# Last expert block added by 0/1 matrices on TensorE, row gathers added into the residual rows by the transfers themselves

## The chip, the cores and the metric

One core of a Trainium2 chip runs the whole program. Its five engines (PE is TensorE, DVE VectorE, ACT ScalarE, POOL GpSimd, SP SyncE) run their own instruction lists and wait on semaphores; 16 DMA engines move data between the device memory (DRAM) and the on-chip memory (SBUF). TensorE writes to PSUM, which has 8 banks. The metric is the device time of one execution in microseconds (us), the median of several runs; lower is better.

## What is computed

One layer of a diffusion backbone: mixing heads, an output projection into the residual stream, then a mixture of experts and a last RMSNorm. The change concerns the end of it. Each of 1024 tokens has 1024 features (fp32) and goes to two of 32 SwiGLU experts:

```
wts = pg_sel * top_p / sum(top_p)                    # two weights a token
h   = silu(xe @ w_gate[e]) * (xe @ w_up[e])          # one block of 128 rows
yb  = h @ w_down[e]
y   = zeros.at[slot_tok].add(yb * slot_w)            # each token: the sum of two rows
x   = x + g2 * y                                     # gated residual
out = rms_norm(x, final_norm_g)
```

## The kernel before

**Routing (Block `b5`).** The router's scores are turned into a place for each of the 2048 (token, expert) pairs: `slf1`, `slf2` (float) and `slot1`, `slot2` (integer) hold, for token t*128+p, the row of its two expert results in the DRAM tensor `y_dram` (in the trace `expert_out`). From these DVE builds 0/1 matrices (L2459), PE multiplies them into a table of which token sits in which row of a block (L2521), and ACT copies the table out (L2334 to L2338). The block ends with a barrier of all engines. SP issues the first 5 expert weights inside it (`EARLY6`), from L2276, 2 MB each.

**Expert steps (Block `b6`).** 19 blocks of 128 rows with a fixed order (`ORDER6`), then a loop over overflow blocks, which runs once here, so 20 steps. SP streams the weights of the experts in a fixed order (`order6`) into a ring of 9 slots of 2 MB, and waits for the step that last read a slot before it fills it again. POOL gathers the 128 token rows of a step from DRAM (L2615), PE transposes them (L2771), multiplies by gate and up (L2781), ACT and DVE form the hidden rows, PE transposes those (L2826) and multiplies by down (L2781 again). DVE scales the result into `ye` (L2722) and ACT stores `ye` into `y_dram` (L2665), where it waits for nothing but `ye`; that is the `result` of a step, made one step later. The first step's start waits for the token gather, and for DVE's load of the gate rows (`gate2`, issued by ACT at L2675).

**The end.** When all 20 stores have landed (L2630), POOL issues 16 row gathers (L2634): for each of the 8 token tiles t, `y1[:, t]` by `slot1` and `y2[:, t]` by `slot2`, 512 KB each. The three rows x1 + y1 + y2 are added in one of three ways: tiles 0, 2, 4 on PE, by multiplying with the identity into PSUM (L2850, `PE_SUMS`); tiles 5, 6 partly on POOL (L2638); the others by two additions on DVE (L2748, L2750). Then ACT squares and sums (L2692) and takes the root (L2694), DVE takes the reciprocal (L2760) and multiplies rows, reciprocal and `gainF` (L2762), and SP stores the tile (L2600). The tiles go in the order `LAST7` = 1, 0, 3, 2, 5, 4, 7, 6. An fp32 product of 128x512 is one call in the program and two instructions in the trace.

Of the kernel before, what the change touches and what calls it, by code (L numbers as in the profile page):

```python
# [84 lines left out]
def trunk(nc, x, c, ctx_in, c_ctx, mod_w, mod_b, norm1_g, norm2_g, w_in,  # L85
# [5 lines left out]
    with ctx:  # L91
        live = []

        def sem(name):
            live.append(nc.alloc_semaphore(name))
            return live[-1]
# [13 lines left out]
        def at(kb, *dims, dt=F32):  # L110

            n = 1
            for d in dims:
                n *= d
            o = int(kb * 256)
            v = arena[:, o:o + n] if o < CUT else small[:, o - CUT:o - CUT + n]
            if dt != F32:
                v = v.bitcast(dt)
            if len(dims) == 2:
                v = v.rearrange("p (a b) -> p a b", a=dims[0])  # L120
            elif len(dims) == 3:
# [57 lines left out]
        xn_dram = nc.dram_tensor("normed_rows", (L, D), F32).ap()  # L179
        y_dram = nc.dram_tensor("expert_out", (NX * P, D), F32).ap()  # L180
        gate_dram = nc.dram_tensor("gate_rows", (2, D), F32).ap()
# [760 lines left out]
        @b2.sync  # L942
        def _(sp):
            sp.dma_start(wpw, conv_pw_w.rearrange("a (k p) n -> p (a k) n", p=P)).then_inc(s2_pw, 16)
            sp.wait_ge(s2_zrow, 1)
            sp.dma_start(y_dram.rearrange("(p b) (a n) -> p (b a) n", p=P, n=256),
                         zrow.unsqueeze(1).broadcast_to([P, NX * D // 256, 256])).then_inc(s2_fill, 16)
            sp.wait_ge(s2_pw, 16)
            sp.wait_ge(s2_fill, 16)
# [1265 lines left out]
        blk_edge, lane_row, tok_col = at(184.25, NB + 1), at(181, P), at(185, NT, 1)  # L2215
        blk_no, lane = at(185.125, 2, NT), at(185.25, 2, NT)

        fifth = ExitStack()
# [9 lines left out]
        s5_gt, s5_rk, s5_hot, s5_exf, s5_ranked, s5_place = sems5("gt rk hot exf ranked place")  # L2228
        s5_xn, s5_lane, s5_tab, s5_table = sems5("xn lane tab table")

# [26 lines left out]
        for piece in order6:  # L2257
# [7 lines left out]
        assert all(held[slot] == (kind, last_rank if kind != "D" else next_rank) for kind, (slot, _) in LOOP_SLOT.items())  # L2265
        final_slot = min((i for i in range(NR) if i not in [slot for slot, _ in LOOP_SLOT.values()]),
                         key=lambda i: released(held[i]))
# [52 lines left out]
        def _(act):  # L2320
# [16 lines left out]
            b = NB + first_row(NS - 1) // P  # L2337
            nc.scalar.activation(loop_w[:, 0:1], psum[:, 4, b:b + 1], ACT.Copy).then_inc(s5_table, 1)  # L2338

        @b5.vector  # L2340
        def _(dve):
# [101 lines left out]
            for sel, sf, slot in ((sel1, slf1, slot1), (sel2, slf2, slot2)):  # L2443
                chain(e.tensor_tensor(sel, sel, pos, ALU.mult))
                chain(e.tensor_reduce(sf, sel, AX.X, ALU.add))
                e.tensor_copy(slot, sf).then_inc(s5_slot, 1)

# [21 lines left out]
            e.tensor_copy(loop_e[0:1, 1:2], exf[0:1, loop_rank:loop_rank + 1])  # L2469
            e.tensor_scalar(loop_n[0:1], bend[0:1, NE - 1:NE], 1.0, None, ALU.add).then_inc(s5_loop, 1)  # L2470

        @b5.tensor
        def _(pe):
# [66 lines left out]

        y1, y2 = at(0, NT, D), at(32, NT, D)
        gainF = at(101, D)
        sq7 = at(113, D)
        yo = at(117, NT, D)
        POOL_SUMS = (5, 6)
        PE_SUMS = {0: 0, 2: 2, 4: 6}
        LAST7 = (1, 0, 3, 2, 5, 4, 7, 6)

        def x2(t):

            if t in PE_SUMS:
                return psum[:, PE_SUMS[t]:PE_SUMS[t] + 2, :].rearrange("p a n -> p (a n)")
            return x1[:, t]

        rows_mark, stores_mark = at(194, 1), at(194.125, 1)
        s7_y = [sem(f"s7_y{t}") for t in range(NT)]
        s7_row, s7_sum, s7_pair, s7_pe, s7_x2, s7_ssq, s7_std, s7_rstd, s7_out, s7_st = (
            sem("s7_" + n) for n in "row sum pair pe x2 ssq std rstd out st".split())

# [14 lines left out]
        def _(sp):  # L2574
# [22 lines left out]
            sp.dma_start(gainF, final_norm_g.partition_broadcast(P)).then_inc(s7_row, 16)  # L2597
            for n, t in enumerate(LAST7):
                sp.wait_ge(s7_out, n + 1)
                sp.dma_start(out[0, t * P:(t + 1) * P, :], yo[:, t]).then_inc(s7_st, 16)  # L2600
# [3 lines left out]
        def _(pool):  # L2604
# [27 lines left out]
            for t in range(NT):  # L2632
                for dst, slot in ((y1, slot1), (y2, slot2)):
                    nc.gpsimd.indirect_dma_start(dst[:, t], None, y_dram[:, :],  # L2634
                                                 bass.IndirectOffsetOnAxis(ap=slot[:, t:t + 1], axis=0)).then_inc(s7_y[t], 16)
            for i, t in enumerate(POOL_SUMS):
                pool.wait_ge(s7_y[t], 32)
                nc.gpsimd.tensor_tensor(y1[:, t], y1[:, t], y2[:, t], ALU.add).then_inc(s7_pair, 1)  # L2638

        @b6.scalar  # L2640
        def _(act):
# [38 lines left out]
            with act.Fori(0, n) as i:  # L2680
                step(i + NS)
            result(n + (NS - 1))

            adds = [t for t in LAST7 if t not in PE_SUMS]
            for n, t in enumerate(LAST7):
                if t in PE_SUMS:
                    act.wait_ge(s7_pe, list(PE_SUMS).index(t) + 1)
                else:
                    act.wait_ge(s7_x2, adds.index(t) + 1)
                if n:  # L2690
                    act.wait_ge(s7_ssq, n)
                nc.scalar.activation(sq7, x2(t), ACT.Square, accum_out=ssq[:, t:t + 1]).then_inc(s7_ssq, 1)  # L2692
                act.wait_ge(s7_ssq, n + 1)
                nc.scalar.activation(rstd[:, t:t + 1], ssq[:, t:t + 1], ACT.Sqrt, bias=epst, scale=1.0 / D).then_inc(s7_std, 1)  # L2694

        @b6.vector
        def _(dve):
# [41 lines left out]

            def rows_added(t):  # L2740

                if t in POOL_SUMS:
                    dve.wait_ge(s7_pair, POOL_SUMS.index(t) + 1)
                    nc.vector.tensor_tensor(x1[:, t], x1[:, t], y1[:, t], ALU.add).then_inc(s7_x2, 1)  # L2744
                    return
                dve.wait_ge(s7_y[t], 32)
                sums = [u for u in LAST7 if u not in POOL_SUMS and u not in PE_SUMS]
                nc.vector.tensor_tensor(x1[:, t], x1[:, t], y1[:, t], ALU.add).then_inc(s7_sum, 1)  # L2748
                dve.wait_ge(s7_sum, sums.index(t) + 1)
                nc.vector.tensor_tensor(x1[:, t], x1[:, t], y2[:, t], ALU.add).then_inc(s7_x2, 1)  # L2750

            for n in range(NT + 1):
                if n < NT and LAST7[n] not in PE_SUMS:
                    rows_added(LAST7[n])
                if n:
                    u = LAST7[n - 1]
                    if n == 1:
                        dve.wait_ge(s7_row, 16)
                    dve.wait_ge(s7_std, n)
                    nc.vector.reciprocal(rstd[:, u:u + 1], rstd[:, u:u + 1]).then_inc(s7_rstd, 1)  # L2760
                    dve.wait_ge(s7_rstd, n)
                    nc.vector.scalar_tensor_tensor(yo[:, u], x2(u), rstd[:, u:u + 1], gainF, ALU.mult, ALU.mult  # L2762
                                                   ).then_inc(s7_out, 1)

        @b6.tensor
        def _(pe):
# [79 lines left out]

            def residual(t, rows, first, last_):
                for hh in range(2):
                    c = slice(512 * hh, 512 * hh + 512)
                    last = nc.tensor.matmul(psum[:, PE_SUMS[t] + hh, :], ident, rows[:, t, c], start=first, stop=last_)  # L2850
                return last

            pe.wait_ge(s6_xA, n + (NS + 1))
# [3 lines left out]
            pe.wait_ge(s6_hT, n + NS)  # L2857
            for t in PE_SUMS:
                residual(t, x1, True, False)
            for t in PE_SUMS:  # L2860
                pe.wait_ge(s7_y[t], 32)
                residual(t, y1, False, False)
                residual(t, y2, False, True).then_inc(s7_pe, 1)

# [26 lines left out]
```

## Time and profile before

| | us |
|---|---|
| median of 3 runs (lowest, highest) | 1627.36 (1626.61, 1629.15) |
| profiled execution, its own time | 1625.35 |
| its span, first to last instruction | 1623.2 |
| PE busy | 1398.3 (86%) |
| DVE, ACT, POOL busy | 718.0, 373.7, 399.2 |
| weights of the experts issued | from 1030.12 on |
| all engines released into the expert steps | 1049.99 |
| `ye` of the last step stored, issued | 1580.95 |
| first row gather issued | 1584.02 |
| last row scaled, ended | 1620.12 |

The times within an execution are counted from its first instruction. A profile page names engines, lines and tiles: `arena` and `small` are the two large SBUF tensors, so that most tiles have one of these names. "Landing" is the time from the issue of a transfer to the last byte's arrival.

### The profile page before, as it was taken

Reading aid. Unit: us, or ns where it says so; the run is one execution under the profiler, and the core shown is the slowest. Engines: PE = TensorE matmul, PEld = TensorE weight load, DVE = VectorE, ACT = ScalarE, POOL = GpSimd, SP = SyncE. Lnnn points to the kernel's source line nnn. Section 1 sums busy time; section 2 is a strip of 40 time slices with the busy share of each in tenths; the row PEclk is TensorE's granted clock in tenths of the full one; section 3 lists DMA queues with packets and bytes.
Section 4 is the critical chain, followed back from the end, with each engine's and each line's share of the span. In section 5 each row is a group of like instructions: output and inputs, shape, how many; then the busy total and the mean of one; then the engine's idle time right before and its main releaser. Section 6 shows DMA issues by size and latency. Waiting matters only on the chain. (4 is left out here: it accounts for less than half of the span.)

```text
span 1623.2 us, 23414 instructions
## 1 busy us (share of the span) xinstructions
PE 1398.3 (86%) x9492; PEld 738.1 (45%) x9492; DVE 718.0 (44%) x1085; ACT 373.7 (23%) x742; POOL 399.2 (25%) x437
## 2 busy tenths in 40 slices
PE   5899999998999897669979997369799999986993
PEld 3334557465454453435879644223244334322341
DVE  3168675754556654871947654701011111100115
ACT  5101102123444444612532122011011101100103
POOL 0100002342656765742548200000000000000005
PEclk9899999999999998889988999579999999988997
DMA  9734200005950000128012403599999999999948
GB/s 356 272 130 156 91 0 0 1 1 190 349 193 1 0 1 10 40 85 101 11 34 81 170 1 113 247 420 427 427 426 414 420 428 426 428 427 427 423 181 315
DMA packets 110127, 333.75 MB, mean 206 GB/s; under 512 B 41756, under 2 KB 74811, under 8 KB 94658
## 3 DMA queue, kind: packets, MB, share of 16 engines
q1 hardware_dynamic: 91124, 297.14, 46.9%
q0 software_dynamic: 5968, 21.50, 3.4%
q10 hardware_dynamic: 12928, 13.63, 2.8%
q8 instruction: 75, 1.23, 0.3%
q14 instruction: 32, 0.25, 0.1%
HBM read 277.98 MB, written 54.27 MB: 205 GB/s over the span
## 5 line engine op out<-in xcount | busy, mean ns | idle before, releaser
L2781 PE MATMUL psum<-arena 128*32 128x512 f32 (+2 forms) x2448 | 437.5, 618 | 46.3 <-DMA arena<-in_expert_w_up 19.0
L2781 PEld LDWEIGHTS psum<-arena 128*32 128x32 f32 (+2 forms) x2448 | 150.5, 129 | 303.8 <-issue 300.2
L963 POOL TENSOR_TENSOR arena<-arena 128x512 f32<-128x512 f32 x112 | 145.3, 1319 | 89.5 <-DVE arena L981 66.1
L868 PE MATMUL psum<-arena 128*128 128x512 f32 (+1 forms) x416 | 166.5, 557 | 0.0
L2711 DVE TENSOR_TENSOR arena<-arena,psum 128x512 f32<-128x512 f32 x20 | 13.8, 688 | 311.1 <-PE psum L2781 311.1
L2615 POOL DMA_INDIRECT arena<-normed_rows,arena x21 | 19.8, 945 | 503.5 <-PE psum L2771 446.4
L415 DVE TENSOR_REDUCE q_hl<-psum 128x1 fp32r<-128x1280 f32 x64 | 94.6, 1478 | 72.2 <-PE psum L407 72.2
L868 PEld LDWEIGHTS psum<-arena 128*128 128x128 f32 x416 | 79.0, 193 | 87.1 <-issue 79.4
L1030 ACT ACTIVATE arena<-psum 128x512 f32<-128x512 f32 x160 | 86.7, 598 | 78.6 <-PE psum L1077 78.5
L875 PE MATMUL psum<-arena 128*128 128x512 f32 (+1 forms) x256 | 85.4, 489 | 0.0
L2722 DVE SCALAR_TENSOR_TENSOR small<-psum,small,arena 128x512 f32<-128x512 f32 x40 | 28.2, 747 | 124.7 <-PE psum L2781 124.7
L362 DVE SCALAR_TENSOR_TENSOR arena<-arena,small 128x1024 f32<-128x1024 f32 x60 | 77.0, 1284 | 1.9
L1087 PE MATMUL psum<-arena 128*64 128x512 f32 x320 | 76.9, 602 | 0.0
L2646 ACT ACTIVATE arena<-psum,small 128x128 f32<-128x128 f32 x84 | 31.6, 456 | 188.1 <-PE psum L2771 188.1
L2133 PE MATMUL psum<-arena 128*128 128x512 f32 x160 | 70.5, 593 | 1.7 <-ACT arena L1988 0.8
L407 PE MATMUL psum<-kTh,qT 128*128 128x512 f32 (+1 forms) x192 | 53.4, 386 | 18.7 <-DVE q_hl L415 18.7
L1075 PE MATMUL psum<-qT,kTh 128*128 128x512 f32 x160 | 66.1, 413 | 3.7 <-DMA arena<-in_conv_pw_w 3.7
L1077 PE MATMUL psum<-qTm,kTl 128*128 128x512 f32 x160 | 63.8, 398 | 0.0
L875 PEld LDWEIGHTS psum<-arena 128*128 128x128 f32 x256 | 48.1, 191 | 34.0 <-issue 30.9
L1815 PE MATMUL psum<-arena 64*64 64x64 f32 x1600 | 55.3, 223 | 9.2 <-ACT arena L1516 4.8
L1815 PEld LDWEIGHTS psum<-arena 64*64 64x64 f32 x1600 | 51.5, 138 | 12.8 <-ACT arena L1516 7.8
L407 PEld LDWEIGHTS psum<-kTh,qT 128*128 128x128 f32 x192 | 31.7, 188 | 53.0 <-DVE q_hl L415 34.3
(403 smaller groups left out, 1866.5 us busy)
## 6 DMA issues: line engine op xcount, KB each, us to landing
arena<-in_expert_w_gate SPq DMA_DIRECT2D x32, 2048.0 KB, 29.5
arena<-in_expert_w_up SPq DMA_DIRECT2D x32, 2048.0 KB, 25.9
arena<-in_expert_w_down SPq DMA_DIRECT2D x32, 2048.0 KB, 27.9
expert_out<-small SPq DMA_DIRECT2D x1, 28672.0 KB, 87.1
arena<-in_mod_w SPq DMA_DIRECT2D x24, 1024.0 KB, 5.5
expert_out<-small ACTq DMA_DIRECT2D x20, 512.0 KB, 10.2
arena<-in_w_in SPq DMA_DIRECT2D x2, 3072.0 KB, 11.7
arena<-in_x SPq DMA_DIRECT2D x8, 512.0 KB, 14.0
```

What stands on the lines that cost most here:

```text
L362: ins = nc.vector.scalar_tensor_tensor(cacc[:, m, :], cvg[:, m, j:j + L], dwT[:, m, j:j + 1], cacc[:, m, :], ALU.mult, ALU.add)
L407: last = nc.tensor.matmul(psum[:, ch, 0:w], qT2[n % 4][:, t * P:(t + 1) * P], kTh[:, n % QH // 4, o:o + w], start=True, stop=True)
L415: nc.vector.tensor_reduce(q_hl[n % 4][:, t, 64:65], psum[:, 0:3, :].rearrange("p a n -> p (a n)")[:, 0:TOK], AX.X, ALU.max, negate=True).t ...
L868: last = nc.tensor.matmul(b[:, 0:nt], w[:, k, i * P:(i + 1) * P], hT[:, k, t0:t0 + nt], **flags)
L875: last = nc.tensor.matmul(b[:, 0:m], hT[:, k, a * P:(a + 1) * P], w3[:, k, c0:c0 + m], **flags)
L963: nc.gpsimd.tensor_tensor(acc[:, p % 2, b], acc[:, p % 2, b], pT[:, order2(p, j, b) % 8], ALU.add).then_inc(s2_add, 1)
L1030: nc.scalar.activation(pT[:, g % 8, :], psum[:, 4 + g % 3, :], ACT.Exp).then_inc(s2_exp, 1)
L1075: nc.tensor.matmul(psum[:, 4 + g % 3, :], kTh[:, n % QH // 4, keys], qT2[n % 4], start=True, stop=False)
L1087: last = nc.tensor.matmul(psum[64 * b:64 * b + 64, 7, :], kvtok[:, j, 128 + 64 * v:192 + 64 * v], pT[:, order2(p, j, b) % 8], start=j == 0 ...
L1815: last = nc.tensor.matmul(psum[r, b + c_, a * HD:(a + 1) * HD], lhs[r, a], rhs[r, a], start=True, stop=True)
L2133: last = nc.tensor.matmul(psum[:, 4 + n % 4, :], mix[k][:, t * P:(t + 1) * P], wo[k][:, hh * 512:(hh + 1) * 512], start=k == 0, stop=k == ...
L2781: last = nc.tensor.matmul(psum[c:c + m, bank, :], lhs[:, k, c:c + m], w.rearrange("p (k f) -> p k f", k=n)[:, k, cols], start=k == 0, stop ...
```

## The change

`y1`, `y2` and the three ways of adding them are gone. The 16 row gathers now have the residual rows `x1[:, t]` as destination and `compute_op=ALU.add`: the transfer itself adds the rows that it fetches to those that are there. First the 8 of `slot1`, then the 8 of `slot2`, of which each waits for the first of its tile.

The result of the last step (the loop's last block) is no longer stored, and the gathers wait for one store less. Rows of that block are pointed at a block of zeros that is added to the end of `y_dram` (NX + 1 blocks). Routing makes for each token tile a 0/1 matrix `last_hot` (which lane of the last block belongs to which token), PE transposes the 8 of them, ACT copies them to SBUF (`last_hotT`). At the end PE multiplies `last_hotT[t]` with `ye`, still in SBUF, into two PSUM banks. For tiles 1, 3, 5, 6 (`PE_SUMS`) PE adds `x1` by the identity on top, and ACT and DVE read the sum from PSUM; for tiles 0, 2, 4, 7 DVE adds the PSUM banks to `x1`. The tiles go in the order 0 to 7, over four pairs of banks.

```
-        y_dram = nc.dram_tensor("expert_out", (NX * P, D), F32).ap()
+        y_dram = nc.dram_tensor("expert_out", ((NX + 1) * P, D), F32).ap()
...
+            act.wait_ge(s5_lhT, 1)
+            for t0, n, b in ((0, 4, 5), (4, 2, 7), (6, 2, 7)):
...
+                last = nc.scalar.activation(dst, psum[:, b, o:o + n * P], ACT.Copy)
+            last.then_inc(s5_lhv, 1)
...
-                e.tensor_copy(slot, sf).then_inc(s5_slot, 1)
...
+            chain(e.tensor_scalar(last_row, bend[:, NE - 1:NE], float(P), float(LOOP_ROW), ALU.mult, ALU.add))
+            e.tensor_tensor(last_lane, slf1, slf2, ALU.max)
+            for n, sf in enumerate((slf1, slf2)):
+                last = e.tensor_scalar(in_last[:, n], sf, last_row[:, 0:1], None, ALU.is_ge)
+            chain(last)
+            e.tensor_scalar(last_lane, last_lane, last_row[:, 0:1], None, ALU.subtract).then_inc(s5_final, 1)
+            for n, sf in enumerate((slf1, slf2)):
+                last = e.tensor_scalar(lane[:, n], sf, -1.0, float(NX * P), ALU.mult, ALU.add)
+            chain(last)
+            chain(e.tensor_tensor(lane, lane, in_last, ALU.mult))
+            dve.wait_ge(s5_final, 1)
+            e.tensor_tensor(last_hot, last_lane.unsqueeze(2).broadcast_to([P, NT, P]),
+                            lane_row.unsqueeze(1).broadcast_to([P, NT, P]), ALU.is_equal).then_inc(s5_lh, 1)
+            for n, (sf, slot) in enumerate(((slf1, slot1), (slf2, slot2))):
+                e.tensor_tensor(slot, sf, lane[:, n], ALU.add).then_inc(s5_slot, 1)
...
+            pe.wait_ge(s5_lh, 1)
+            for t in range(NT):
+                last = nc.tensor.transpose(psum[:, 5 + t // 4 * 2, t % 4 * P:(t % 4 + 1) * P], last_hot[:, t], ident)
+            last.then_inc(s5_lhT, 1)
...
-            pool.wait_ge(s6_yst, (n + NS) * 16)
+            pool.wait_ge(s6_yst, (n + (NS - 1)) * 16)
+            pool.wait_ge(s5_slot, 2)
...
+            for n, slot in enumerate((slot1, slot2)):
+                for t in range(NT):
+                    if n:
+                        pool.wait_ge(s7_y[t], 16)
+                    nc.gpsimd.indirect_dma_start(x1[:, t], None, y_dram[:, :],
+                                                 bass.IndirectOffsetOnAxis(ap=slot[:, t:t + 1], axis=0),
+                                                 compute_op=ALU.add).then_inc(s7_y[t], 16)
...
-            result(n + (NS - 1))
...
+            for t in range(NT):
+                b = PAIR7[t % 4]
+                if t >= 4:
...
+                summed = t in PE_SUMS
+                for hh in range(2):
+                    last = nc.tensor.matmul(psum[:, b + hh, :], last_hotT[t], ye[:, 512 * hh:512 * hh + 512],
+                                            start=True, stop=not summed)
+                if summed:
+                    pe.wait_ge(s7_y[t], 32)
+                    for hh in range(2):
+                        last = nc.tensor.matmul(psum[:, b + hh, :], ident, x1[:, t, 512 * hh:512 * hh + 512],
+                                                start=False, stop=True)
+                last.then_inc(s7_pe, 1)
```

The slot in which the last down weights land (`final_slot`) is picked by a rule with one condition more, and is the same slot as before.

**DVE at the end of routing.** The rows are instructions in program order, with output, inputs and shape. Before, ahead of the barrier (the branch row):

```order
L2465 TENSOR_REDUCE arena<-arena 1x32
L2466 TENSOR_SCALAR arena<-arena 1x32
L2467 CAST small<-arena 1x31
L2468 CAST small<-arena 1x1
L2469 CAST small<-arena 1x1
L2470 TENSOR_SCALAR small<-arena 1x1
L2525 UNCONDITIONAL_BRANCH
```

Now, in the same place:

```order
L2478 TENSOR_SCALAR small<-arena 1x1
L2480 TENSOR_SCALAR arena<-arena 128x1
L2481 TENSOR_TENSOR arena<-arena 128x8
L2483 TENSOR_SCALAR arena<-arena 128x8 x2
L2485 TENSOR_SCALAR arena<-arena 128x8
L2487 TENSOR_SCALAR arena<-arena 128x8 x2
L2489 TENSOR_TENSOR arena<-arena 128x16
L2491 TENSOR_TENSOR small<-arena 128x1024
L2494 TENSOR_TENSOR small<-arena 128x8 x2
L2553 UNCONDITIONAL_BRANCH
```

Eleven instructions stand between the last one of before and the barrier; L2491 makes `last_hot`, L2494 the two integer slots, whose casts stood earlier. Behind L2491 PE has 8 transposes (L2550) and ACT 3 copies (L2346), both ahead of the barrier.

**PE after the last down product.** Before, the identity products of tiles 0, 2, 4 (`x1`, then `y1` and `y2`) in one row, since they read alike:

```order
L2813 REGISTER_ALU
L2815 REGISTER_ALU
L2781 MATMUL psum<-arena 128x512 x8
L2853 REGISTER_ALU
L2850 MATMUL psum<-arena,small 128x512 x18
```

Now (rows with `small` alone multiply `last_hotT` with `ye`, those with `arena,small` the identity with `x1`):

```order
L2887 MATMUL psum<-small 128x512 x4
L2892 MATMUL psum<-arena,small 128x512 x2
L2887 MATMUL psum<-small 128x512 x4
L2892 MATMUL psum<-arena,small 128x512 x2
L2887 MATMUL psum<-small 128x512 x4
L2892 MATMUL psum<-arena,small 128x512 x2
L2887 MATMUL psum<-small 128x512 x2
L2892 MATMUL psum<-arena,small 128x512 x2
L2887 MATMUL psum<-small 128x512 x2
```

Each tile has now two products that need only `ye`, and tiles 1, 3, 5, 6 two more that need both gathers of their tile; PE goes through them in order.

## Rows read from the trace of the kernel before

**Rows 1.** The page: GB/s moved by the transfers, in 40 slices of 40.6 us.

```profile
GB/s 356 272 130 156 91 0 0 1 1 190 349 193 1 0 1 10 40 85 101 11 34 81 170 1 113 247 420 427 427 426 414 420 428 426 428 427 427 423 181 315
```

**Rows 2.** The chain that ended last, in order of time: start, us, what.

```profile
1468.07 36.01 DMA arena<-in_expert_w_up
...
1544.55 13.74 PE psum L2781 x32
...
1580.95 2.67 DMA expert_out<-small
...
1584.02 0.96 POOL arena L2634
...
1617.13 1.16 ACT arena L2692 x2
```

**Rows 3.** Timeline, end of routing: start, us, engine line op.

```profile
1044.17 1.23 DVE L2459 TENSOR_TENSOR arena<-arena 128x1024 f32<-128x1024 f32 x1
...
1047.91 0.17 DVE L2466 TENSOR_SCALAR arena<-arena 1x32 f32<-1x32 f32 x1
1048.12 0.17 DVE L2467 CAST small<-arena 1x31 int32<-1x31 f32 x1
1048.21 0.13 DVE L2468 CAST small<-arena 1x1 int32<-1x1 f32 x1
...
1048.33 0.13 DVE L2470 TENSOR_SCALAR small<-arena 1x1 int32<-1x1 f32 x1
...
1049.53 0.19 ACT L2338 ACTIVATE small<-psum 128x1 f32<-128x1 f32 x1
1049.99 0.82 ACTq L2675 DMA_DIRECT2D arena<-gate_rows  x2
```

**Rows 4.** Timeline, first expert step; idle time and its releaser in brackets.

```profile
1063.56 1.97 PE L2771 MATMUL psum<-small,arena 128*128 128x128 f32 x8 [14.36 <-DMA arena<-normed_rows,arena]
...
1077.64 0.60 ACT L2652 ACTIVATE arena<-psum 128x512 f32<-128x512 f32 x1 [9.27 <-PE psum L2781]
```

**Rows 5.** The 1st and the 10th weight issue of L2276, each with its landing time.

```profile
L2276 SPq DMA_DIRECT2D arena<-in_expert_w_gate x1: 357/357/357, 1030.1 to 1030.1; - x1
...
DMA to landing us min/median/max: 7.6/7.6/7.6
...
L2276 SPq DMA_DIRECT2D arena<-in_expert_w_down x1: 338/338/338, 1077.8 to 1077.8; - x1
...
DMA to landing us min/median/max: 9.5/9.5/9.5
```

**Rows 6.** Timeline, the last step and the end.

```profile
1568.53 0.36 ACTq L2665 DMA_DIRECT2D expert_out<-small  x1
...
1578.74 1.41 DVE L2722 SCALAR_TENSOR_TENSOR small<-psum,small,arena 128x512 f32<-128x512 f32 x2 [11.02 <-PE psum L2781]
...
1590.85 5.58 PE L2850 MATMUL psum<-arena,small 128*128 128x512 f32 x8 [7.20 <-DMA arena<-expert_out,small]
...
1612.21 8.28 SPq L2600 DMA_DIRECT2D out<-arena  x4
...
1615.88 1.22 DVE L2744 TENSOR_TENSOR arena<-arena 128x1024 f32<-128x1024 f32 x1
```

**Rows 7.** The row gathers of L2634, all 16 and the last alone: ns, times, landing.

```profile
L2634 POOL DMA_INDIRECT arena<-expert_out,small x16: 936/938/1529, 1584.0 to 1603.3; - x16
...
DMA to landing us min/median/max: 4.3/6.4/8.4
...
L2634 POOL DMA_INDIRECT arena<-expert_out,small x1: 937/937/937, 1603.3 to 1603.3; - x1
...
DMA to landing us min/median/max: 8.4/8.4/8.4
```

**Rows 8.** Stretches: us, busy PE, PEld, DVE, ACT, POOL, clock, DMA share, GB/s.

```profile
1590.00:1595.00 5.00, 4.16 (x6) 1.85 (x7) 0.95 (x1) 0.00 (x0) 3.75 (x4) 0.53 0.96 350
1600.00:1605.00 5.00, 3.57 (x9) 1.44 (x8) 4.78 (x6) 2.25 (x7) 4.08 (x4) 1.00 1.03 416
```

More of the change, by code:

```diff
@@ L946, in _ @@
             sp.dma_start(y_dram.rearrange("(p b) (a n) -> p (b a) n", p=P, n=256),
-                         zrow.unsqueeze(1).broadcast_to([P, NX * D // 256, 256])).then_inc(s2_fill, 16)
+                         zrow.unsqueeze(1).broadcast_to([P, (NX + 1) * D // 256, 256])).then_inc(s2_fill, 16)
             sp.wait_ge(s2_pw, 16)
@@ L2216, in trunk @@
         blk_no, lane = at(185.125, 2, NT), at(185.25, 2, NT)
+        last_row, in_last, last_lane = at(185.375, 1), at(185.5, 2, NT), at(185.625, NT)
+        last_hot = at(194.5, NT, P)
+        last_hotT = [at(203.75 + .5 * t if t < 6 else 201.25 + .5 * (t - 6), P) for t in range(NT)]
         fifth = ExitStack()
@@ L2228, in trunk @@
         s5_gt, s5_rk, s5_hot, s5_exf, s5_ranked, s5_place = sems5("gt rk hot exf ranked place")
-        s5_xn, s5_lane, s5_tab, s5_table = sems5("xn lane tab table")
+        s5_xn, s5_lane, s5_tab, s5_table, s5_final, s5_lh, s5_lhT, s5_lhv = sems5("xn lane tab table final lh lhT lhv")
         FT = FE // P
@@ L2265, in trunk @@
         assert all(held[slot] == (kind, last_rank if kind != "D" else next_rank) for kind, (slot, _) in LOOP_SLOT.items())
-        final_slot = min((i for i in range(NR) if i not in [slot for slot, _ in LOOP_SLOT.values()]),
+        final_slot = min((i for i in range(NR) if RING_KB[i] >= 64 and i not in [slot for slot, _ in LOOP_SLOT.values()]),
                          key=lambda i: released(held[i]))
@@ L2338, in _ @@
             nc.scalar.activation(loop_w[:, 0:1], psum[:, 4, b:b + 1], ACT.Copy).then_inc(s5_table, 1)
+            act.wait_ge(s5_lhT, 1)
+            for t0, n, b in ((0, 4, 5), (4, 2, 7), (6, 2, 7)):
+                dst = at(203.75 + .5 * t0 if t0 < 6 else 201.25, n * P)
+                o = (t0 - 4) * P if t0 else 0
+                last = nc.scalar.activation(dst, psum[:, b, o:o + n * P], ACT.Copy)
+            last.then_inc(s5_lhv, 1)
         @b5.vector
@@ L2539, in trunk @@
         s6_X, s6_xA, s6_xD, s6_sg, s6_h, s6_H, s6_hT, s6_yD, s6_yst, s6_g2 = sems6("X xA xD sg h H hT yD yst g2")
-        y1, y2 = at(0, NT, D), at(32, NT, D)
         gainF = at(101, D)
@@ L2544, in trunk, with last_part @@
         yo = at(117, NT, D)
-        POOL_SUMS = (5, 6)
-        PE_SUMS = {0: 0, 2: 2, 4: 6}
-        LAST7 = (1, 0, 3, 2, 5, 4, 7, 6)
+        PE_SUMS = (1, 3, 5, 6)
+        PAIR7 = (0, 2, 6, 4)
+        adds = [t for t in range(NT) if t not in PE_SUMS]
+        def last_part(t):
+            return psum[:, PAIR7[t % 4]:PAIR7[t % 4] + 2, :].rearrange("p a n -> p (a n)")
         def x2(t):
-            if t in PE_SUMS:
-                return psum[:, PE_SUMS[t]:PE_SUMS[t] + 2, :].rearrange("p a n -> p (a n)")
-            return x1[:, t]
+            return last_part(t) if t in PE_SUMS else x1[:, t]
         rows_mark, stores_mark = at(194, 1), at(194.125, 1)
         s7_y = [sem(f"s7_y{t}") for t in range(NT)]
-        s7_row, s7_sum, s7_pair, s7_pe, s7_x2, s7_ssq, s7_std, s7_rstd, s7_out, s7_st = (
-            sem("s7_" + n) for n in "row sum pair pe x2 ssq std rstd out st".split())
+        s7_row, s7_pe, s7_x2, s7_ssq, s7_std, s7_rstd, s7_out, s7_st = (
+            sem("s7_" + n) for n in "row pe x2 ssq std rstd out st".split())
         def trips(eng):
@@ L2597, in _ @@
             sp.dma_start(gainF, final_norm_g.partition_broadcast(P)).then_inc(s7_row, 16)
-            for n, t in enumerate(LAST7):
-                sp.wait_ge(s7_out, n + 1)
+            for t in range(NT):
+                sp.wait_ge(s7_out, t + 1)
                 sp.dma_start(out[0, t * P:(t + 1) * P, :], yo[:, t]).then_inc(s7_st, 16)
@@ L2629, in _ @@
             nc.gpsimd.tensor_tensor(rows_mark, epst, epst, ALU.add)
-            pool.wait_ge(s6_yst, (n + NS) * 16)
+            pool.wait_ge(s6_yst, (n + (NS - 1)) * 16)
+            pool.wait_ge(s5_slot, 2)
             nc.gpsimd.tensor_tensor(stores_mark, epst, epst, ALU.add)
[L2632 to L2638, printed above, removed]
+            for n, slot in enumerate((slot1, slot2)):
[5 more added lines that the diff above has]
+                                                 compute_op=ALU.add).then_inc(s7_y[t], 16)
         @b6.scalar
@@ L2681, in _ @@
                 step(i + NS)
-            result(n + (NS - 1))
-            adds = [t for t in LAST7 if t not in PE_SUMS]
-            for n, t in enumerate(LAST7):
+            for t in range(NT):
                 if t in PE_SUMS:
-                    act.wait_ge(s7_pe, list(PE_SUMS).index(t) + 1)
+                    act.wait_ge(s7_pe, t + 1)
                 else:
                     act.wait_ge(s7_x2, adds.index(t) + 1)
-                if n:
-                    act.wait_ge(s7_ssq, n)
+                if t:
+                    act.wait_ge(s7_ssq, t)
                 nc.scalar.activation(sq7, x2(t), ACT.Square, accum_out=ssq[:, t:t + 1]).then_inc(s7_ssq, 1)
-                act.wait_ge(s7_ssq, n + 1)
+                act.wait_ge(s7_ssq, t + 1)
                 nc.scalar.activation(rstd[:, t:t + 1], ssq[:, t:t + 1], ACT.Sqrt, bias=epst, scale=1.0 / D).then_inc(s7_std, 1)
@@ L2738, in _, with last_added, finished @@
             result(n + (NS - 1), (n + (NS - 1)) * 16)
[L2740 to L2763, printed above, removed]
+            def last_added(t):
+                dve.wait_ge(s7_pe, t + 1)
+                nc.vector.tensor_tensor(x1[:, t], x1[:, t], last_part(t), ALU.add).then_inc(s7_x2, 1)
+            def finished(t):
+                if t == 0:
+                    dve.wait_ge(s7_row, 16)
+                dve.wait_ge(s7_std, t + 1)
+                nc.vector.reciprocal(rstd[:, t:t + 1], rstd[:, t:t + 1]).then_inc(s7_rstd, 1)
+                dve.wait_ge(s7_rstd, t + 1)
+                nc.vector.scalar_tensor_tensor(yo[:, t], x2(t), rstd[:, t:t + 1], gainF, ALU.mult, ALU.mult
+                                               ).then_inc(s7_out, 1)
+            for t in range(NT + 1):
+                if t in adds:
+                    dve.wait_ge(s7_y[t], 32)
+                    last_added(t)
+                if t:
+                    finished(t - 1)
         @b6.tensor
@@ L2845, in _ @@
             down(n + (NS - 1), [(0, P, ring6[slot])])
[L2847 to L2851, printed above, removed]
             pe.wait_ge(s6_xA, n + (NS + 1))
@@ L2857, in _ @@
             pe.wait_ge(s6_hT, n + NS)
[L2858 to L2863, printed above, removed]
+            pe.wait_ge(s5_lhv, 1)
+            pe.wait_ge(s6_yD, n + NS)
+            for t in range(NT):
+                b = PAIR7[t % 4]
+                if t >= 4:
+                    if t - 4 in PE_SUMS:
+                        pe.wait_ge(s7_out, t - 3)
+                    else:
+                        pe.wait_ge(s7_x2, adds.index(t - 4) + 1)
+                summed = t in PE_SUMS
[8 more added lines that the diff above has]
+                last.then_inc(s7_pe, 1)
         sixth.close()
```

## The prediction

> **What bounds the kernel now.** I read the page's slices first, then the chain of waits in order of time, then timelines of the two places that the change touches. The slices show that from about 1055 us to 1545 us the transfers run at 414 to 428 GB/s without a gap [rows 1]: in the expert steps the weight stream is the limit, and the chain shows PE waiting for it once more for a long time, until 1468.07 + 36.01 = 1504.08 [rows 2]. From there the chain is PE's own work up to the last `ye`, which is ready at 1580.15 [rows 6]. Then the end begins: the store of `ye` lands (2.67 us), POOL issues the first gather at 1584.02 [rows 2], 16 gathers follow 1.29 us apart, and the last lands at 1603.3 + 8.4 = 1611.7 [rows 7]. Here the transfers are the limit again: 416 GB/s at a DMA share of 1.03 between 1600 and 1605 [rows 8]. From 1611.7 to the span's end at 1623.2 remain 11.5 us of additions and norms.
>
> **The change part by part.**
>
> *Routing gets longer.* The casts of the two slots go, some 0.09 us each by the spacing of such small operations [rows 3]. Behind the old last instruction (start 1048.33, end 1048.46) come eleven others. Of these, what stands ahead of `last_hot` is four dependent steps at 0.21 us (spacing of L2466 and L2467) and four independent ones at 0.09 (L2467 and L2468): 1.2 us. `last_hot` is an operation of the size and kind of L2459, 1.23 us [rows 3]. It ends at 1048.3 + 1.2 + 1.2 = 1050.7. PE then transposes 8 tiles: 1.97 us by L2771, as many tiles of the same size after a pause [rows 4], until 1052.7. ACT copies 512, 256 and 256 columns: 0.60 us for 512 [rows 4], about 0.4 each for 256 (between that and 0.19 for one column [rows 3]), 1.4 in all, until 1054.1. Before, ACT's last copy ended at 1049.72 [rows 3]. The barrier falls 4.4 us later, and behind it are queued the token gather, the gate rows and the sixth weight.
>
> Is that covered? The first PE work waits for the token gather, so the whole first step moves by 4.4, and with it the 10th weight, which SP can issue only when the first gate product has released its slot, at 1077.8 [rows 5]. The 1st weight, issued to idle transfer engines, landed in 7.6 us; the 10th took 9.5 [rows 5], so there were 1.9 us of older work ahead of it. An issue 4.4 later finds the queue empty, and a gap of 2.5 us opens in a stream that then runs without a gap until 1545 and can't catch up. **Cost 2.5**, between 0 (more is queued than I count) and 4.4.
>
> *The gathers start earlier.* They wait for the 19th store, not the 20th. It was issued at 1568.53 [rows 6]; a store takes 2.67 [rows 2], so it landed at 1571.2, where POOL got the 20th at 1583.6. **Gain 12.4**: the first gather comes at 1571.6, with the shift of routing at 1574.1. The weights are all in by then, so nothing competes but 512 KB of `gainF`.
>
> *The gathers become accumulating.* No row of this trace shows an accumulating transfer. From below it costs what a plain gather costs where transfers limit: 512 KB at 416 GB/s, 1.26 us [rows 8]. But to add, the engine must also fetch the 512 KB that lie in the destination. If those bytes pass at the same rate, a gather takes twice as long, 2.52. From above, if one transfer is not overlapped with the next: 4.3 us, the landing time of a gather that ran alone [rows 7]. I take 2.52, since a fetch of the destination can't be left out and the rows show the DMA engines fully busy with plain ones. **Cost 16 x 1.26 = 20.2.** POOL's issue of 0.94 us [rows 7] stays hidden beneath that, even doubled. The second gather of a tile waits for the first, but is issued seven gathers later, so that this wait is met.
>
> The Trainium skill (Collectives: The Full Stack, The bandwidth ceiling) states a rule that speaks against this part: a reducing transfer reads two sources through one ring, and measured 1.93 times slower than a copy. By it a gather would take 2.43, and the sum would be 1.4 us lower than mine, an estimate from that page; by the plain rows alone the transfers would end 20 us earlier. No row here shows an adding transfer.
>
> *The end after the last gather.* Transfers, in order: first gather 1574.1; 3.05 us from issue to the first data's completion (4.3 less its own 1.25 [rows 7]); 16 x 2.52 = 40.3; `gainF` 1.26; and stores of finished tiles, which share the engines. Before, four of eight stores were issued ahead of the last gather's landing (four are left at 1612.21 [rows 6]); now tiles 0 to 4 will be out before tile 7's second gather, so five, 6.3. Last landing: 1574.1 + 3.05 + 40.3 + 1.26 + 6.3 = 1625.0. After it, tile 7: one addition 1.22 [rows 6], then what stood behind ACT's last square, 1617.13 [rows 2] to 1623.2, 6.1. **End at 1632.3.** The same count for the kernel before gives 1584.02 + 3.05 + 20.2 + 5.0 = 1612.3 where the rows have 1611.7, so the sum below is made of differences.
>
> *PE's 24 products.* 48 instructions at 0.43 us (13.74 for 32 [rows 2]) are 20.6 us, 5.2 for two tiles. At gather rates of 2 x 2.52 plus one or two stores for two tiles PE is just covered. After a pause the granted clock was 0.53 of full, the lower level, and 8 instructions took 5.58 us [rows 6, 8]; that comes early, when tile 1 has arrived, and is caught up by tile 6. The additions that go (8 on DVE become 4, and POOL's 2) lay beside the transfers: nothing. If the transfers don't cover PE, it ends last, which is the first rival.
>
> **The sum.** Routing +2.5, earlier start -12.4, accumulating +20.2, `gainF` now among the gathers +1.3, a fifth store ahead of the last landing +1.3, finish of 7.3 for 11.5, -4.2: +8.7. The profiled execution took 1625.35, its span and 2.15 around it, and is 2.0 below the median of the three runs; the difference is added to the median: 1627.36 + 8.7 = **1636.1**.
>
> **The rivals.**
>
> *Plain rate.* The fetch of the destination is hidden and a gather keeps 1.26. Then all have landed near 1604 and PE becomes the bound: `ye` comes at 1582.7, four products (tiles 0 and 1) are done early, tile 1's gathers have landed at 1574.1 + 3.05 + 10 x 1.26 + 1.26 = 1591.0; 8 instructions at the low clock 5.6, the other 32 at 0.43, 13.8: 1610.4. Plus 7.3: 1617.7, or -5.5: **1621.9**. For it: the share of 1.03 can't tell reading from writing [rows 8]. Against: both reads pass the same 16 engines. The two meet at about 2.0 us a gather: below that the kernel is not slower.
>
> *Not overlapped.* Each gather holds its queue for 4.3: 1574.1 + 16 x 4.3 + 1.3 = 1644.2, with two stores left over 2.5 and 7.3: 1654.0, +31: **1658**. For it: a sum must be read before it is written. Against: plain gathers overlapped with ease, 1.29 apart at landing times of 6.4 [rows 7].
>
> *Covered.* The routing delay meets a queue that is deep enough (0 in place of 2.5) and the stores go beside the reads of the accumulating gathers (6.3 less): 8.7 - 8.8 = -0.1: **1627.3**. For it: SP issues weights far ahead. Against: the 10th weight's landing time shows 1.9 us to spare, not 4.4 [rows 5].
>
> **How the numbers follow.** About 0.2% (3.3 us) is what a measurement of this kernel can tell from no change. Forecast 0.49 (slower 0.46, within 0.03); plain rate 0.26 (faster 0.21, within 0.05, if the shift is larger or DVE falls behind); not overlapped 0.12 (slower); covered 0.13 (within 0.09, slower 0.04). Together faster 0.21, within 0.17, slower 0.62. The range leaves out the not-overlapped case and the best of the plain rate (0.07): 1620 to 1647; 1647 is a gather of 3.2 us. The forecast's own range, with routing at 0 to 4.4 and three to seven stores ahead of the last landing, is 1631 to 1641.
>
> **What would show it.** Right: the new L2667's gathers land 2.4 to 2.6 us apart, first issue at 1574 +- 2, barrier near 1054.4, a dip in GB/s around 1080 to 1085, and the first PE work waiting for rows after tile 1. If landings are 1.3 apart, the step on accumulating is wrong and PE's row of products ends last. If the first gather comes at 1571.6, the shift was covered. What would make it most wrong: a rate of the accumulating transfer that no row here can give.

## The result and the profile after

The kernel after takes **1635.83 us** (median of 4 runs, 1635.66 to 1637.47), the kernel before, on the same chip, 1627.07 (4 runs, 1626.61 to 1629.15): ratio 1.0055, 95% interval 1.0043 to 1.0068. It is 8.8 us slower; the forecast was 1636.1, 8.7 slower. The profiled execution of after took 1635.75 with a span of 1633.6 (before: 1623.2); its mean granted clock was 0.94, as before.

The page's slices, GB/s in 40 parts of 40.8 us, answer to [rows 1]. The long stretch at 411 to 429 is the same; the last slice has 242 where it had 315.

```profile
GB/s 360 270 124 155 90 0 0 1 1 215 349 176 1 0 1 10 48 99 79 14 100 12 168 0 112 306 414 424 429 425 411 424 425 428 427 427 428 407 171 242
```

The timeline of after at the end of routing (start, us, engine line operation, idle time before and its releaser) answers to [rows 3, 4]:

```profile
1048.33 0.13 DVE L2480 TENSOR_SCALAR arena<-arena 128x1 f32<-128x1 f32 x1
...
1049.60 1.23 DVE L2491 TENSOR_TENSOR small<-arena 128x1024 f32<-128x1024 f32 x1
...
1050.88 1.52 PE L2550 MATMUL psum<-small 128*128 128x128 f32 x8 [3.45 <-DVE small L2491]
1052.44 1.15 ACT L2346 ACTIVATE small<-psum 128x512 f32<-128x512 f32 x3 [4.49 <-PE psum L2550]
1053.85 0.83 ACTq L2706 DMA_DIRECT2D arena<-gate_rows  x2
...
1067.21 1.97 PE L2795 MATMUL psum<-small,arena 128*128 128x128 f32 x8 [14.81 <-DMA arena<-normed_rows,arena]
...
1069.32 1.37 DVE L2733 TENSOR_SCALAR arena<-psum,small 128x128 f32<-128x128 f32 x4 [18.35 <-PE psum L2795]
```

The new row stands nearly as it was counted: `last_hot` done at 1050.8 (counted: 1050.7), transposes at 1052.4 (1052.7), copies at 1053.6 (1054.1). The barrier opens at 1053.85, 3.9 later than in [rows 3].

Four of the stretches of 1 us in which the 10th weight is due (columns as in [rows 8]: us, busy PE, PEld, DVE, ACT, POOL, clock, DMA share, GB/s) show the gap that follows; in after that weight was issued at 1080.28, 2.5 later than in [rows 5]:

```profile
1079.00:1080.00 1.00, 1.00 (x16) 0.36 (x12) 0.00 (x0) 0.00 (x0) 0.00 (x0) 1.00 0.93 389
1080.00:1081.00 1.00, 1.00 (x16) 0.27 (x12) 0.00 (x0) 0.60 (x1) 0.00 (x0) 1.00 0.39 164
1081.00:1082.00 1.00, 1.00 (x12) 0.25 (x8) 0.00 (x0) 0.00 (x0) 0.00 (x0) 1.00 1.34 295
1082.00:1083.00 1.00, 1.00 (x16) 0.36 (x12) 0.00 (x0) 0.00 (x0) 0.00 (x0) 1.00 0.62 229
```

The same four stretches of before:

```profile
1079.00:1080.00 1.00, 1.00 (x16) 0.30 (x12) 0.00 (x0) 0.00 (x0) 0.00 (x0) 1.00 1.04 442
1080.00:1081.00 1.00, 1.00 (x16) 0.38 (x12) 0.00 (x0) 0.00 (x0) 0.00 (x0) 1.00 1.06 426
1081.00:1082.00 1.00, 1.00 (x15) 0.27 (x8) 0.00 (x0) 0.00 (x0) 0.00 (x0) 1.00 0.91 377
1082.00:1083.00 1.00, 1.00 (x16) 0.30 (x12) 0.00 (x0) 0.00 (x0) 0.00 (x0) 1.00 1.07 459
```

The difference of the four pairs, 627 us x GB/s in sum, is 1.5 us of a stream of 428.

The row gathers of after (L2667) answer to [rows 7], three stretches to [rows 8]:

```profile
L2667 POOL DMA_INDIRECT arena<-expert_out,small x16: 1541/1550/1607, 1574.2 to 1602.1; - x16
...
DMA to landing us min/median/max: 6.1/14.5/22.8
```

```profile
1590.00:1595.00 5.00, 0.00 (x0) 0.00 (x0) 0.00 (x0) 0.00 (x0) 4.09 (x4) 0.57 1.07 213
1595.00:1600.00 5.00, 0.00 (x0) 0.00 (x0) 0.00 (x0) 0.00 (x0) 4.32 (x3) 0.50 1.06 211
1600.00:1605.00 5.00, 0.00 (x0) 0.00 (x0) 1.04 (x1) 0.00 (x0) 3.10 (x2) 0.50 1.06 210
```

The DMA engines are as full as with plain gathers (share 1.06 against 1.03), but 210 GB/s arrive, not 416: 512 KB take 2.50 us. PE and ACT do nothing in these 15 us, DVE only at their very end. POOL issues a gather every 1.85 us (1.55 and 0.30 between), faster than they are served, so landing times grow from 6.1 to 22.8; the last lands at 1602.09 + 22.8 = 1624.9.

The chain of after that ended last, from the last gather that anyone waited for (start, us, what), answers to [rows 2, 6]:

```profile
1590.97 15.45 DMA arena<-expert_out,small
...
1606.46 3.78 PE psum L2892 x4
1610.24 3.96 PE psum L2887 x8
1614.20 1.72 PE psum L2892 x4
1615.92 3.43 PE psum L2887 x8
1619.35 1.72 PE psum L2892 x4
1621.07 1.72 PE psum L2887 x4
1622.78 1.72 PE psum L2892 x4
1624.50 1.73 PE psum L2887 x4
...
1626.33 1.23 DVE arena L2771
1627.58 1.16 ACT arena L2721 x2
...
1629.29 1.28 DVE arena L2779
```

PE waits for tile 1's second gather until 1606.41 and then has no pause until 1626.23. Tile 7's rows had landed at 1624.9: PE, not the last gather, ends last, by 1.3 us. The transfers still set when PE can start.

### The profile page after: what moved, and what is told of

Its sections match the earlier page's. It is cut to its first block and busy times, and to the rows that moved or that the text cites. A ratio compares the mean times of both kernels' runs of the same rounds, so it can differ in the third digit from the quotient of the medians.

```text
span 1633.6 us, 23460 instructions
## 1 busy us (share of the span) xinstructions
PE 1403.0 (86%) x9512; PEld 738.0 (45%) x9512; DVE 714.4 (44%) x1090; ACT 375.4 (23%) x745; POOL 403.2 (25%) x435
## 5 line engine op out<-in xcount | busy, mean ns | idle before, releaser
L2645 POOL DMA_INDIRECT arena<-normed_rows,arena x21 | 19.9, 946 | 505.1 <-PE psum L2795 445.1
L2751 DVE SCALAR_TENSOR_TENSOR small<-psum,small,arena 128x512 f32<-128x512 f32 x40 | 28.2, 747 | 126.7 <-PE psum L2805 126.7
```

## The experiments

My theory had four parts: the additions at the end of routing delay the stream by some 2.5 us; the earlier start gains 12; an adding gather takes twice the time of a plain one and costs 20; tile 7's finish follows the last landing. The rivals were that adding is free or costs something other than bytes, that PE sets the end, and that routing is covered. All ratios are against the kernel before, run on the same chip.

**Gathers without the addition.** The residual is then overwritten instead of added to; everything else stays.

```
-                        bass.IndirectOffsetOnAxis(ap=slot[:, t:t + 1], axis=0),
-                        compute_op=ALU.add).then_inc(s7_y[t], 16)
+                        bass.IndirectOffsetOnAxis(ap=slot[:, t:t + 1], axis=0)).then_inc(s7_y[t], 16)
```

> The changed kernel with plain row gathers: the same 16 transfers in the same order into the same rows, but without the addition, so each gather overwrites what lies there and the residual is left out. Theory (an adding transfer also fetches its destination, so that its bytes count twice): the gathers fall back to 1.25 to 1.30 us apart (from 2.50), POOL's issue to 0.94 us (from 1.55), all have landed near 1602, and PE's 48 instructions end last: span about 1618, ratio to before 0.995 to 0.998. Rival (the rate comes from the order of the gathers, two per tile with a wait between, or from one destination for both): they stay above 1.8 us apart and the span stays above 1628, ratio above 1.002.

Measured: 1619.84 (5 runs), ratio 0.9964 (0.9949 to 0.9978), span 1617.8. Its gathers, a stretch of 5 us, and the end of its chain:

```profile
L2667 POOL DMA_INDIRECT arena<-expert_out,small x16: 937/941/961, 1570.8 to 1589.5; - x16
...
DMA to landing us min/median/max: 4.4/8.0/9.5
```

```profile
1585.00:1590.00 5.00, 0.00 (x0) 0.00 (x0) 1.18 (x1) 0.00 (x0) 3.78 (x5) 0.56 1.02 419
```

```profile
1590.12 3.78 PE psum L2891 x4
...
1608.66 1.73 PE psum L2886 x4
...
1610.48 1.23 DVE arena L2770
```

One argument of the call halves the rate (419 to 210 GB/s) and lengthens the issue on POOL (0.94 to 1.55 us). The ratios are 0.0091 apart, 14.8 us. From the first gather to the span's end it is 47.0 us here and 59.4 after. The transfers alone lost more: last landing 28.2 us after the first issue here, 50.7 after. The rest is taken back because without the addition PE's row of products is the bound, as the plain-rate rival had it. That the rival's span, 1617.7, is met so closely is luck: it counts 43.6 us from a first gather at 1574.1, and here 47.0 follow a first gather at 1570.8.

**Routing's additions alone.** The kernel before, with the eleven DVE instructions, the transposes and the copies, whose results nobody reads; the old casts stay.

```
+            e.tensor_tensor(last_hot, last_lane.unsqueeze(2).broadcast_to([P, NT, P]),
+                            lane_row.unsqueeze(1).broadcast_to([P, NT, P]), ALU.is_equal).then_inc(s5_lh, 1)
...
+            pe.wait_ge(s5_lh, 1)
+            for t in range(NT):
+                last = nc.tensor.transpose(psum[:, 5 + t // 4 * 2, t % 4 * P:(t % 4 + 1) * P], last_hot[:, t], ident)
```

> The kernel before with the routing's additions alone (last_hot, its 8 transposes, 3 copies, the slot arithmetic into spare places), none of whose results is used; the end is that of before. Theory: the barrier falls 3.9 us later, the stream of weights has a gap of about 2.5 us once its first 9 slots are full, and everything behind it is late by that: ratio 1.0014 to 1.0018, first row gather 2.3 to 2.9 us later than 1584.0. Rival (covered, the 2.6 us of the changed kernel have another cause): ratio 0.9997 to 1.0004, first row gather within 0.7 us of 1584.0.

Measured: 1628.92 (12 runs) against 1626.39, ratio 1.0018 (1.0007 to 1.0028): 2.9 us, 1.1 to 4.6. The other sign missed: in the profiled execution the first row gather came at 1584.61, only 0.6 later, where the rival had it. The earlier stages of an execution vary by some us, so times are better taken from the first weight's issue (1030.12 in before, 1029.51 here). By these the 19th store is 3.0 us late, but the first gather only 1.2: PE's last 16 down products took 8.84 us in before, at a granted clock of 0.66 from 1570 to 1575, and 7.14 here, at 1.00. So the delay reaches the end of the stream and isn't covered; in this execution the last step hid a part of it.

**The same work behind the barrier.** After, with all of it but the first instruction moved to the start of the expert steps, where DVE, PE and ACT wait for the first token gather.

```
-            pe.wait_ge(s5_lh, 1)
-            for t in range(NT):
-                last = nc.tensor.transpose(psum[:, 5 + t // 4 * 2, t % 4 * P:(t % 4 + 1) * P], last_hot[:, t], ident)
-            last.then_inc(s5_lhT, 1)
...
+            pe.wait_ge(s5_lh, 1)
+            for t in range(NT):
+                last = nc.tensor.transpose(psum[:, 5 + t // 4 * 2, t % 4 * P:(t % 4 + 1) * P], last_hot[:, t], ident)
+            last.then_inc(s5_lhT, 1)
             tokens(0)
```

> The changed kernel with the routing's additions moved behind the barrier, into the time in which DVE, PE and ACT wait for the first token gather. Theory: the barrier is back near 1050, the first adding gather is issued near 1571.6 in place of 1574.2, the end is earlier by as much, span 1630.5 to 1631.5, ratio 1.0037 to 1.0042. Rival (the delay is not the barrier's): first gather within 0.7 us of 1574.2, ratio 1.005 to 1.006.

Measured: 1631.32 (7 runs), ratio 1.0033 (1.0020 to 1.0046), span 1631.4. Timeline at the barrier:

```profile
1050.47 0.83 ACTq L2682 DMA_DIRECT2D arena<-gate_rows  x2
...
1051.61 1.22 DVE L2727 TENSOR_TENSOR small<-arena 128x1024 f32<-128x1024 f32 x1
...
1052.89 1.97 PE L2868 MATMUL psum<-small 128*128 128x128 f32 x8 [3.20 <-DVE small L2727]
1054.89 1.15 ACT L2687 ACTIVATE small<-psum 128x512 f32<-128x512 f32 x3 [4.69 <-PE psum L2868]
```

Again from the first weight's issue, the barrier stands 19.6 us behind it here, 19.9 in before and 23.7 in after; the 19th store 538.7, 538.4 and 541.0. The work is the same and now costs next to nothing: by the 19th store 2.3 us are back. The stretches of this kernel from 1079 to 1083 show no gap (410, 426, 459 and 393 GB/s). The ratios, 1.0055 and 1.0033, are 3.6 us apart, but their intervals overlap, so the times alone don't give the size.

**The gathers start as late as before.** After, with one wait more ahead of the first gather: for the last `ye`.

```
             pool.wait_ge(s5_slot, 2)
+            pool.wait_ge(s6_yD, n + NS)
```

> The changed kernel whose gathers also wait for the last ye, as a price of the start: first gather near 1583.1 in place of 1574.2. Theory (the adding transfers set the end): the last gather lands 8.9 us later, near 1633.8, and the span grows by 7.5 to 9, to 1641 to 1643, ratio 1.010 to 1.011. Rival (PE's row of 24 products sets the end by itself and the transfers are only just ahead): the span grows by less than 4, ratio below 1.008.

Measured: 1641.13 (4 runs), ratio 1.0098 (1.0077 to 1.0118), 7.0 us above after's by the ratios. Two rows of its chain, the last `ye` and the first gather:

```profile
1578.18 1.42 DVE small L2752 x2
...
1580.00 1.61 POOL arena L2668
```

The profiled span, 1637.2, misses the 1641 to 1643 that I had put and is only 3.6 above after's, as the rival had it. But the first weight was issued 3.5 us earlier than in after (1026.73 against 1030.19); from there to the end it is 7.1 us more. From the last `ye` the end comes 57.6 us later, 50.8 in after: +6.8, for a first gather that starts 9.0 later against that point. The transfers limit the end, since a later start is paid for the most part; had PE set the end from `ye` on, hardly any of it would have shown. It is below what I had put: `gainF` (1.3 us) went ahead of the gathers here (it landed 1.3 us after the first of them was issued), and some 1 us is left unexplained.

**Tile 6 off PE.** After, with tile 6 added by DVE, so that four instructions go from the end of PE's row.

```
-        PE_SUMS = (1, 3, 5, 6)
+        PE_SUMS = (1, 3, 5)
```

> The changed kernel with tile 6 added on DVE, not on PE, so that PE's products of tiles 6 and 7 wait for no gather. Theory (PE ended 1.3 us behind the last landing because tile 7's product stood behind tile 6's wait): the last addition follows the last landing by less than 0.3 us, the way from the last landing to the span's end is 7.3 to 7.5 (8.7 in the changed kernel), ratio 1.003 to 1.006, not to be told from the changed kernel by its time. Rival (DVE has no room for a fifth addition): the end comes later, ratio above 1.007.

Measured: 1633.13 (4 runs), ratio 1.0045 (1.0029 to 1.0061), span 1629.0. The end of its chain:

```profile
1599.19 22.47 DMA arena<-expert_out,small
1621.68 1.23 DVE arena L2771
...
1624.65 1.28 DVE arena L2779
```

Now DVE's addition of tile 7 waits for the last gather itself (1621.66). From the last landing to the span's end it is 7.3 us; in after 8.7. PE's 1.3 us in after are thus confirmed within executions; the intervals of the two ratios overlap, so the times alone don't tell it.

**Early start without the addition.** After, with plain gathers into `y1` and `y2`, tile by tile; three tiles are added on PE, two partly on POOL, three on DVE; routing's work stands behind the barrier. It leaves nothing of the result out.

```
-        PE_SUMS = (1, 3, 5, 6)
+        y1, y2 = at(0, NT, D), at(32, NT, D)
+        PE_SUMS = (1, 4, 6)
+        POOL_SUMS = (5, 7)
...
+            for t in range(NT):
+                for dst, slot in ((y1, slot1), (y2, slot2)):
+                    nc.gpsimd.indirect_dma_start(dst[:, t], None, y_dram[:, :],
+                                                 bass.IndirectOffsetOnAxis(ap=slot[:, t:t + 1], axis=0)).then_inc(s7_y[t], 16)
```

> The early start, the last block by 0/1 matrices and the additions to routing behind the barrier are kept; the gathers are plain again, into two buffers of their own, tile by tile. Tiles 1, 4, 6 are added on PE, 5 and 7 first on POOL and then on DVE, 0, 2, 3 on DVE. Theory (early start worth 12.4 us, adding transfers 20, a plain version keeps the start): all gathers have landed near 1597, PE's 32 + 4 x 6 instructions and DVE's additions end near 1611, span 1613 to 1617, ratio 0.993 to 0.9965. Rival (DVE or PE takes back what the transfers gave, as in the plain run of the changed kernel, where PE ended 9 us behind them): span 1620 or more, ratio above 0.998.

Measured: **1619.18** (5 runs), ratio 0.9952 (0.9938 to 0.9966), span 1618.2, 1.2 above what I expected (it is the longest of the five; the others are 1614.7 to 1617.7). It beats both kernels, before by 7.8 us by the ratio, 6.8 by the medians. A stretch of it and the end of its chain:

```profile
1585.00:1590.00 5.00, 5.00 (x13) 2.16 (x12) 2.21 (x3) 2.62 (x4) 4.08 (x4) 1.00 1.01 398
```

```profile
1581.36 3.67 PE psum L2905 x8
1585.03 5.15 PE psum L2912 x12
...
1609.07 1.73 PE psum L2905 x4
...
1610.89 1.23 DVE arena L2785
```

PE never pauses from 1581.36 to 1610.8: its products are the bound now. Tile 1 arrives early enough for that, and the granted clock stays at 1.00 (5.15 us for 12 instructions; after had 3.78 for its first 4, behind its pause at a granted clock of 0.50).

**What the price of adding hangs on.** Three kernels fetch less, so that their sums lack the other columns: adding gathers of half rows (256 KB), plain ones of half rows, adding ones of quarter rows. Of the first the edit is

```
-                    nc.gpsimd.indirect_dma_start(x1[:, t], None, y_dram[:, :],
+                    nc.gpsimd.indirect_dma_start(x1[:, t, 0:D // 2], None, y_dram.rearrange("r (h n) -> (r h) n", h=2),
```

> The changed kernel whose adding gathers fetch half rows: 128 rows of 512 columns (256 KB) each, added to the left half of the residual rows; the right halves and the proper choice of rows are left out. Theory (the cost is bytes, source and destination both fetched): a gather needs 1.26 us of transfer, so POOL's issue of 1.55 + 0.30 becomes the limit: 1.85 us apart, DMA share near 0.7, last landing about 6 us after the last issue (22.8 in the changed kernel). Rival (a fixed price for each added row): 2.5 us apart as with whole rows, DMA share above 1, the last landing more than 15 us behind its issue.

Measured: one run of 1624.32, span 1622.1. The stretch from 1590 on, with no other transfer of size:

```profile
1590.00:1595.00 5.00, 0.61 (x1) 0.50 (x2) 1.22 (x1) 1.09 (x2) 4.08 (x4) 0.50 0.95 145
```

The rival, the full price for each added row, fell: POOL sets the pace, as the theory had it (a gather every 1.88 us), and the last gather lands 6.2 us behind its issue. But the theory's share missed: the engines are at 0.95, not near 0.7. Half the bytes take more than half the engine time. That called for the other two: plain gathers of half rows (this edit and that of the first experiment together), and quarter rows:

```
-                    nc.gpsimd.indirect_dma_start(x1[:, t], None, y_dram[:, :],
+                    nc.gpsimd.indirect_dma_start(x1[:, t, 0:D // 4], None, y_dram.rearrange("r (h n) -> (r h) n", h=4),
```

> The half-row gathers (128 rows of 512 columns, 256 KB) without the addition: the residual, the right halves and the proper choice of rows are left out. Asks how much of the DMA share of 0.94 at 144 GB/s of the adding half rows belongs to half rows as such. If a plain gather's cost is bytes alone (1.27 us at a share of 1.02 for 512 KB), POOL's issue every 1.245 us leaves the transfers at a share of 0.51 to 0.55 in the stretch without other transfers; if half of it is a price for each row, at 0.75 to 0.8.

> Adding gathers of quarter rows (128 rows of 256 columns, 128 KB); three quarters of each row and the proper choice of rows are left out. From whole rows (2.50 us at a share of 1.06: 2.65) and half rows (1.86 us at 0.94: 1.75) a straight line gives 0.85 us for 128 rows as such and 0.9 us for each 256 KB: a share of 1.3 / 1.86 = 0.70 at 70 GB/s. Bytes alone would give 0.36.

Measured: one run each, 1617.98 (span 1615.9) and 1623.84 (1621.8). The plain half rows first, then two stretches of the quarter rows:

```profile
1585.00:1590.00 5.00, 1.37 (x2) 0.83 (x3) 1.22 (x1) 1.19 (x3) 3.78 (x5) 0.68 0.76 220
```

```profile
1590.00:1595.00 5.00, 0.00 (x0) 0.00 (x0) 1.22 (x1) 0.06 (x1) 4.39 (x3) 0.66 0.57 78
1595.00:1600.00 5.00, 4.47 (x7) 2.01 (x8) 1.45 (x2) 3.71 (x6) 4.08 (x4) 0.66 0.46 65
```

Engine time of one gather of 128 rows is its bytes by GB/s, times the share:

| bytes a row | plain, us | adding, us | ratio |
|---|---|---|---|
| 4096 | 524288 / 419 x 1.02 = 1.28 | 524288 / 211 x 1.06 = 2.63 | 2.06 |
| 2048 | 262144 / 220 x 0.76 = 0.91 | 262144 / 145 x 0.95 = 1.72 | 1.90 |
| 1024 | not run | 0.93 and 0.96 | |

Shorter rows cost more for each byte with plain gathers too: 0.76, within the 0.75 to 0.8 that I had put for a price of which half goes by the row, where bytes alone would give a share near 0.5. So that isn't the addition's doing. Adding costs about twice a plain gather at either length. The straight line that I drew through the first two lengths (0.85 a gather and 0.9 for each 256 KB) gave 1.3 for quarter rows and fell, as did bytes alone (0.66): how the price depends on the length of a row stays open.

## Why the prediction was right

| step | predicted | measured |
|---|---|---|
| barrier of routing | 4.4 later | 3.9 |
| 10th weight issued | 4.4 later | 2.5 |
| stream lost there | 2.5 | 1.5 at once; 2.5 by the 19th store |
| first gather | 1574.1 | 1574.21 |
| one adding gather | 2.52 | 2.50 |
| last landing | 1625.0 | 1624.9 |
| PE at the end | just covered | last by 1.3 |
| from tile 7's addition to the end | 7.3 | 7.3 |
| end of the span | 1632.3 | 1633.6 |
| median | 1636.1 | 1635.83 |

**The adding gather** was the step that decided, and no row of before had its price. The bound "a fetch of the destination is a second transfer through the same engines" gave it within 1%, and plain gathers in the same kernel gave back 15 us. What is shown is the price, twice a plain gather; that a fetch of the destination is its cause is argued, since an engine that adds at half its rate for another reason would look the same here. The not-overlapped rival fell with 2.50 us a gather at landing times of up to 22.8; the plain rate is what the kernel without the addition shows. The rule cited from the Trainium skill (Collectives: The Full Stack, The bandwidth ceiling), written for transfers between cores, gives two reads through one ring as the cause of a ratio of 1.93. The trace agrees in the ratio, 2.50 / 1.26 = 1.98 in time; no run here shows the two reads.

**Routing** came out right in sum with two misses in it that roughly cancel. The barrier's 3.9 us did not reach the 10th weight whole. In before DVE's first step waited for the gate rows until 1067.21:

```profile
1067.21 1.36 DVE L2704 TENSOR_SCALAR arena<-psum,small 128x128 f32<-128x128 f32 x4 [18.74 <-DMA arena<-gate_rows]
```

In after it waits for PE only (the last two of the rows at the barrier, above: PE's transposes end at 1069.2, DVE starts at 1069.32), and of the 3.9 only 2.5 were left. In return less was covered than the 1.9 I had taken from landing times: of 2.5 later, 1.5 show as a gap at once. Over the eight kernels with the additions ahead of the barrier the 19th store was issued 0.8 to 3.0 us later than in before, against the first weight; on the mean 2.3. The covered rival fell with the run of the additions alone.

**The earlier start** was right to 0.1 us, the cancelling misses of routing included, and with it the wait that was said to decide it (the 19th store, issued at 1571.14).

**The transfers at the end** again hide two misses. By my count tile 1's second gather should have landed at 1574.1 + 3.05 + 10 x 2.52 + 1.26 = 1603.6; it came at 1606.4. From there to the last landing I had six gathers and five stores, 15.1 + 6.3 = 21.4; it took 18.5. Gathers are in flight side by side, so a part of the later ones had been moved by 1606.4; the sum of bytes was right, the order in which they end was not.

**PE's products** is the step that was wrong, by 1.3 us. I let PE catch up by tile 6. From 1606.46 it had 40 instructions to do, 17.2 us at 0.43 and 2.6 more for the lower clock (granted 0.57, 0.50 and 0.50 in the three stretches ahead); that is 19.8, and only 18.5 us remained until the last landing. A start 2.9 us earlier, as I had counted it, would have covered it. The kernel without tile 6 on PE shows the 1.3 us gone.

Of the profiled pair the spans differ by 10.4 us, the medians by 8.8. The prediction's own two counts differ as well: its sum gives 8.7, its end at 1632.3 is 9.1 above the span of before. That 8.7 lies so near the medians' 8.8 is partly luck, of a size of 1 to 2 us, as the scatter of the stages ahead shows.

## What to carry to other kernels

Where transfers already set the pace, letting a gather add into its destination doubles the time that limits, and saves work on engines that for the most part was done beside it: price such a gather as two transfers. Take such a change apart: the kernel that keeps the earlier start and the 0/1 matrices, with plain gathers and the preparation behind the barrier, was 7 to 8 us faster than before. Preparation that nobody needs for 500 us belongs behind a barrier, where engines wait anyway, not ahead of it.

## What was not expected of the hardware

- Asking for the addition lengthens POOL's issue of one gather of 128 rows from 0.94 to 1.55 us, whatever the length of a row (1.54 to 1.55 at 1024, 2048 and 4096 bytes). With half rows it is POOL, at 1.88 us a gather, that sets the pace.
- Half rows are no half price: at 2048 bytes a row plain gathers move 220 GB/s at a share of 0.76, an estimated 289 at a full one by that ratio, where whole rows have 419 at 1.02.
